# Transposing attention probabilities by a product with a diagonal of reciprocal sums

### Which function is being tuned?

```python
score = jnp.where(causal[None], score, -jnp.inf)
top_val, top_idx = lax.top_k(score, topk)
k_sel = k[b_ar, top_idx]
v_sel = v[b_ar, top_idx]
s = jnp.einsum('bqhd,bqkhd->bqhk', qb, k_sel).astype(jnp.float32) * (dh ** -0.5)
s = jnp.where(jnp.isfinite(top_val)[:, :, None, :], s, -jnp.inf)
p = jax.nn.softmax(s, axis=-1).astype(v.dtype)
return jnp.einsum('bqhk,bqkhd->bqhd', p, v_sel)
```

### What was edited?

The probabilities stay unnormalised. VectorE only takes the reciprocal of the row sums. ScalarE multiplies the identity by these reciprocals, one 128x128 diagonal matrix for each head of the item, kept in four pairs of buffers. TensorE makes an ordinary product of each block of probabilities with that diagonal, where it made a transpose; the result is the transposed and normalised block. A new semaphore, `inv_diag`, goes from ScalarE to TensorE, and back to VectorE for the reuse of the sums. Three of the buffers lie where other data of the mixer lay, so ScalarE waits once per layer for the convolution taps to be added.

```diff
--- before.py
+++ after.py
@@ -252,6 +252,10 @@
         pair_s = [[tile(spare, U_HI + 2 * b + i) for i in range(2)] for b in range(4)]
         early_s = [[spare[:, S * k + at:S * k + at + P * (i + 1)] for k, at in to]
                    for i, to in enumerate((((H_HI, 0), (H_HI, P)), ((H_HI + 1, 0), (H_HI + 1, 2 * P)), ((3 * KT, 0), (3 * KT + 1, 0))))]
+
+        inv_of = [[o[:, P * e:P * e + P] for e in range(2)] for o in (
+            view(11264, 2 * P), spare[:, (3 * KT + 7) * S:(3 * KT + 7) * S + 2 * P],
+            spare[:, (3 * KT + 7) * S + 2 * P:(3 * KT + 8) * S], spare[:, U_LO * S + 3328:U_LO * S + 3328 + 2 * P])]
 
         def pair_of(i):
 
@@ -356,6 +360,7 @@
         masked = sem("masked")
         s_mm, s_min, p_exp, p_norm, t_mm, t_set, pv_mm = (
             sem(n) for n in ("s_mm", "s_min", "p_exp", "p_norm", "t_mm", "t_set", "pv_mm"))
+        inv_diag = sem("inv_diag")
         o_rounded, o_ready = sem("o_rounded"), sem("o_ready")
         mem_sq, mem_v, mem_i, mem_n, mem_tr, gm_rounded, gm_ready = (
             sem(n) for n in ("mem_sq", "mem_v", "mem_i", "mem_n", "mem_tr", "gm_rounded", "gm_ready"))
@@ -686,11 +691,14 @@
                             values_half(n0 + c, c - C_V, u_hi, u_lo)
                     n = i - LAG
                     if 0 <= n < 16:
-                        pe.wait_ge(p_norm, s0 + n + 1)
+                        pe.wait_ge(inv_diag, 16 * l + n + 1)
                         for e in range(2):
                             if n:
                                 pe.wait_ge(t_set, t0 + 2 * (n - 1) + e + 1)
-                            transposes(t_mm, pair_of(n)[e], n % 4 + 1, T_BANK[e])
+                            for j in range(n % 4 + 1):
+                                ins = mm(bank[T_BANK[e]][:, j * P:(j + 1) * P], pair_of(n)[e][:, j * P:(j + 1) * P],
+                                         inv_of[n % 4][e], start=True, stop=True)
+                            ins.then_inc(t_mm, 1)
                     if n >= 5 and n % 4 == 1:
                         pv_pair(n // 4 - 1)
                     if i == 6:
@@ -1089,6 +1097,16 @@
 
                 s0, t0 = SCORES1 * l, TRANS1 * l
                 for i in range(16 + LAG + 3):
+                    n = i - 2
+                    if 0 <= n < 16:
+                        if n == 0:
+                            act.wait_ge(tap_added, ADDED * (l + 1))
+                        act.wait_ge(p_norm, s0 + n + 1)
+                        if n >= 4:
+                            act.wait_ge(t_mm, t0 + 2 * (n - 4) + 2)
+                        for e in range(2):
+                            ins = a(inv_of[n % 4][e], ident, ACT.Copy, scale=row_inv[2 * (n % 4) + e])
+                        ins.then_inc(inv_diag, 1)
                     n = i - LAG
                     if 0 <= n < 16:
                         c, t = n // 4, n % 4
@@ -1615,13 +1633,11 @@
                                 ALU.add, ALU.min, neg_max[2 * b + e])
                         ins.then_inc(s_min, 1)
                     if 1 <= i < 17:
-                        b, n = (i - 1) % 4, P * ((i - 1) % 4 + 1)
+                        b = (i - 1) % 4
                         v.wait_ge(p_exp, s0 + i)
-                        chain.done(v, nc.vector.reciprocal(small[:, 16 + 2 * b:18 + 2 * b], small[:, 8 + 2 * b:10 + 2 * b]))
-                        for e in range(2):
-                            p_ = pair_of(i - 1)[e][:, 0:n]
-                            ins = ts(p_, p_, row_inv[2 * b + e], None, ALU.mult)
-                        ins.then_inc(p_norm, 1)
+                        if i > 4:
+                            v.wait_ge(inv_diag, 16 * l + i - 4)
+                        nc.vector.reciprocal(small[:, 16 + 2 * b:18 + 2 * b], small[:, 8 + 2 * b:10 + 2 * b]).then_inc(p_norm, 1)
                     if i < len(LATE_ROUNDS):
                         top_rounds(rounds_before(C_V2 - 1) + sum(LATE_ROUNDS[:i]), rounds_before(C_V2 - 1) + sum(LATE_ROUNDS[:i + 1]))
                     if i == 2:
```

### What does the profiler show before the change?

The page is one execution under the profiler, slowest core; times in us unless marked ns, Lnnn a source line. Parts: engine busy times, 40 slices in busy tenths (PEclk is TensorE's granted clock), DMA queues, the critical chain, the costliest instruction groups (busy, mean ns, idle before and its releaser), DMA issues.

```text
span 3608.3 us, 46383 instructions
## 1 busy us (share of the span) xinstructions
PE 3539.0 (98%) x16438; PEld 2829.2 (78%) x16438; DVE 1981.3 (55%) x2900; ACT 1232.0 (34%) x1955; POOL 582.9 (16%) x404
## 2 busy tenths in 40 slices
PE   8999998999999999999899999999999999999998
PEld 6888775877887788877587788887878878888886
DVE  5444797555444644469755544456554455554444
ACT  4222355333222322235533322234432233432222
POOL 0000384211000300037420200040200011030002
PEclk9999999999999999999999999999999999999999
DMA  5332331323332333233133333232233323223331
GB/s 151 95 93 83 91 82 53 105 83 93 93 95 82 103 93 94 86 94 83 49 99 92 93 93 93 85 91 71 71 93 95 95 85 93 59 82 94 93 94 63
DMA packets 617237, 319.01 MB, mean 88 GB/s; under 512 B 12144, under 2 KB 615176, under 8 KB 617096
## 3 DMA queue, kind: packets, MB, share of 16 engines
q1 hardware_dynamic: 617096, 317.15, 30.4%
HBM read 314.75 MB, written 2.10 MB: 88 GB/s over the span
## 4 chain that ended last, share of the span: by engine, by line
PE 91%; DVE 3%; ACT 2%; POOL 2%; issue 1%; DMA 0%; POOLq 0%; DVEq 0%; SPq 0%; ACTq 0%
PE bank L484 27%; PE bank L486 27%; PE bank L485 27%; PE bank L592 2%; PE bank L594 1%; PE bank L593 1%; POOL mem L1868 1%; PE bank L578 1%; PE bank L766 1%; POOL mem L1869 1%; DVE w_lo L1304 1%; PE bank L802 1%; PE bank L828 1%; PE bank L574 1%; PE bank L860 0%
## 5 line engine op out<-in xcount | busy, mean ns | idle before, releaser
L948 ACT ACTIVATE w_hi<-raw 128x1024 fp32r<-128x1024 f32 x602 | 635.8, 1059 | 1642.1 <-PE bank L486 1640.9
L484 PE MATMUL bank<-u_hi,w_hi 128*128 128x512 f32 x2832 | 1139.3, 402 | 4.4 <-DVE u_lo L1308 2.0
L486 PE MATMUL bank<-u_hi,w_lo 128*128 128x512 f32 x2832 | 1121.2, 396 | 0.0
L485 PE MATMUL bank<-u_lo,w_hi 128*128 128x512 f32 x2832 | 1114.2, 393 | 0.0
L1304 DVE TENSOR_TENSOR w_lo<-raw,w_hi 128x1024 fp32r<-128x1024 f32 x602 | 799.1, 1330 | 553.1 <-ACT w_hi L948 552.8
L484 PEld LDWEIGHTS bank<-u_hi,w_hi 128*128 128x128 f32 x2832 | 532.1, 188 | 142.9 <-issue 12.8
L485 PEld LDWEIGHTS bank<-u_lo,w_hi 128*128 128x128 f32 x2832 | 532.3, 188 | 132.8 <-issue 6.2
L486 PEld LDWEIGHTS bank<-u_hi,w_lo 128*128 128x128 f32 x2832 | 532.0, 188 | 132.3
L484 PE MATMUL bank<-h_hi,w_hi 128*128 128x512 f32 (+1 forms) x1568 | 609.0, 388 | 2.7 <-DVE h_lo L1308 2.1
L486 PE MATMUL bank<-h_hi,w_lo 128*128 128x512 f32 (+1 forms) x1568 | 605.6, 386 | 0.0
L485 PE MATMUL bank<-h_lo,w_hi 128*128 128x512 f32 (+1 forms) x1568 | 602.9, 384 | 0.0
(11 more groups left out here) (232 smaller groups left out, 2850.5 us busy)
## 6 DMA issues: line engine op xcount, KB each, us to landing
raw<-in_w_in SPq DMA_DIRECT2D x96, 512.0 KB, 3.7
raw<-in_ffn_w_gate SPq DMA_DIRECT2D x88, 512.0 KB, 3.8
raw<-in_ffn_w_up SPq DMA_DIRECT2D x88, 512.0 KB, 3.8
raw<-in_ffn_w_down SPq DMA_DIRECT2D x64, 512.0 KB, 3.7
raw<-in_w_gate SPq DMA_DIRECT2D x44, 512.0 KB, 3.8
raw<-in_w_up SPq DMA_DIRECT2D x44, 512.0 KB, 3.8
raw<-in_w_out SPq DMA_DIRECT2D x32, 512.0 KB, 4.1
raw<-in_xa_wkv SPq DMA_DIRECT2D x32, 512.0 KB, 3.8
```

The source lines that it names most:

```text
L484: mm(o, w_hi[:, s, w], rhs_hi[:, r], start=k == order[0], stop=False)
L485: mm(o, w_hi[:, s, w], rhs_lo[:, r], start=False, stop=False)
L486: ins = mm(o, w_lo[:, s, w], rhs_hi[:, r], start=False, stop=k == order[-1])
L948: a(w_hi[:, p.slot, :], raw[:, p.slot, :], ACT.Copy).then_inc(rounded, 1)
```

### How long did it take before?

| what | value |
|---|---|
| time, median of 3 runs (lowest to highest) | 3610.52 us (3609.34 to 3610.81) |
| the profiled execution: its own time, and its span | 3610.18 us, 3608.3 us |
| TensorE (PE) busy, share of the span | 3539.0 us, 98% |
| weight loads (PEld) | 2829.2 us, 78% |
| VectorE (DVE) | 1981.3 us, 55% |
| ScalarE (ACT) | 1232.0 us, 34% |
| GpSimd (POOL) | 582.9 us, 16% |
| mean granted clock of TensorE, share of full speed | 0.994 |

### What was expected?

It took VectorE to bound the start of each layer's sparse attention and TensorE its second half. Terms of +3.8, -2 and about 0 gave +1.8 us per layer, +3.6 for both: 3614 us, range 3606 to 3622.

### Did it help?

The edit hardly moved the run time (+0.26%).

The changed kernel takes 3619.88 us (median of 10 runs, 3619.24 to 3620.81) against 3610.32 us before (median of 10 runs); the ratio is 1.0026, 95% interval 1.0017 to 1.0034. So it is slower by 9.6 us, or by 6 to 12 us over the interval.

The account below looks back on a forecast made before the run.

Parts of the forecast that it names:

- The price of the doubling: TensorE in sparse attention: a product priced at twice a transpose (0.136 us), 2.7 us more for a head pair's 20 blocks.
- The middle head pairs: Two middle head pairs per layer: TensorE needs 11.9 us where a pair took 10, +3.8 us together.
- The start: Start of each layer's sparse attention: TensorE's wait for VectorE ends earlier, doubled products run partly at half clock; -2 us.
- The last part: Last head pair of each layer, without scores: the added 2.7 us mostly fills waits of TensorE; about 0.
- ScalarE's price: 32 diagonal copies per layer: 0.42 us for two, 6.7 us for 16 pairs, fitting into ScalarE's idle time.
- The strongest way to the other side: VectorE sets the whole start: 7.7 - 3.8 = 3.9 us gained per layer, 3602.7 us; faster by over 0.2% got 0.09.

### Why was the prediction right on the direction and too small in size?

The prediction was 3614 us, in a range of 3606 to 3622: a loss of 3.6 us. Measured were 3619.88 us, a loss of 9.6. That is inside the range, but in the outcome (slower by over 0.2%) to which the prediction gave 0.31, not in the one to which it gave 0.60.

The main cause of the loss: a true f32 product of a 128x128 block is two TensorE instructions, a transpose is one. Replacing the transposes by products, and nothing else, took the kernel from 3610.3 to 3620.1 us, as much as the 9.6 us of the full change. The Trainium skill, Perfetto Trace Analysis, section Transposes, says that a logical transpose should be issued as a transpose and not as a standard matmul; this case's trace agrees, with 160 instructions per layer where there were 80.

The prediction cut a layer's sparse attention into a start, two middle head pairs and a last part, and added up their changes to 3.6 us for both layers. In the traces the two stages became 11.4 us longer (the rest of the kernel 1.2 shorter). Of the 7.7 us between 11.4 and 3.6, 4.9 lie in the start, 1.8 in the last part and 1.0 in the middle pairs: every term erred to the same side.

- *The price of the doubling was right.* The prediction took 2.7 us more for the 20 blocks of a head pair, from 0.136 us per transpose. After, 16 product instructions take 2.05 us (0.128 each) where 8 transposes took 1.09.
- *The middle head pairs were right.* Predicted 11.9 us each where they took about 10; measured 12.19 and 12.20 in both layers. That is +4.2 and +4.4 us per layer for the two, against +3.8 predicted. With products but without ScalarE's diagonals they took 12.2 and 11.6 us, +3.6 and +3.8 in the two layers, the predicted size. TensorE was busy for 9.20 of 10 us there, so added work had little gap to go into.
- *The start is the step that failed.* The prediction counted -2 us per layer in the start, as the balance of VectorE's relief and doubled products at half clock. Measured: +0.7 and +0.2. Over both layers this term was off by 4.9 us (0.7 + 0.2 + 4). The -2 was the whole relief and left nothing to pay for what was added: with transposes, without VectorE's multiplications and without diagonals, the start took 19.1 and 18.3 us in the two layers where it had taken 20.65 and 20.70. With products in place of those transposes it took 19.5 and 19.3; with the diagonals as well, 21.4 and 20.9. The doubled products in the first head pair's last two items run mostly at the half clock (granted 0.51 from 560 to 570 us): 2.90 and 2.80 us for 12 and 16 instructions that later take 1.60 and 2.05, where 6 and 8 single transposes had taken 1.51 and 1.97. The diagonals hold back the copies from PSUM that TensorE waits for: its two waits for them in the start are 1.50 and 2.21 us, and 0.91 and 1.63 without diagonals. Part of the difference is the clock (without diagonals 0.66 in the same stretch), and the trace without diagonals is of an execution of 3613.2 us, where that kernel's median is 3618.2; so how the loss divides between products and diagonals stays open.
- *The last part was off.* Predicted about 0; measured +0.25 in the first layer and +1.6 in the second. In the first layer of the kernel before, the clock had fallen there (0.87 from 600 to 610 us), which hides the cost. In the second layer, at full clock in every one of these traces, the part took 11.99 us with transposes, 12.49 with products and 13.55 with products and diagonals. So the doubled products mostly did fill waits there, as predicted; what the prediction lacked was ScalarE.
- *ScalarE's price was too low, and it was not free.* The prediction took 0.42 us for two copies of 128x128 from a row of copies out of PSUM; a pair of diagonals takes 0.68, so 10.9 us of ScalarE per layer and not 6.7. It said that they fit into idle time and put them at nothing. With transposes put back and the diagonals kept, ScalarE was busy for 9.94 of 10 us in one stretch and the kernel took 3612.0 us, against 3607.1 without diagonals. Beside products the medians show less: 3619.9 us with diagonals, 3618.2 without, a difference smaller than what the intervals can tell apart. But the traces show where they cost: in the start as above, and at full clock in the third head pair (12.20 us with them, 11.62 without) and in the last part (13.55, 12.49).
- *The strongest way to the other side* was that VectorE alone set the start, gave back 7.7 us there and left a gain of 3.9 us per layer. It fails on size: with VectorE's multiplications taken away and nothing added in their place, the start became only 1.6 and 2.4 us shorter in the two layers, and the whole kernel went only from 3610.3 to 3607.1 us.

What stays open: how the smaller parts, VectorE's gain of 2 to 3 us and ScalarE's cost of 2 to 5 us by the medians, divide. Their intervals overlap. The cost of the product does not depend on that: transposes changed to products cost 9.8, 11.2 and 7.9 us in the three settings of the other two engines.

### What carries over to other kernels?

Before folding a scale into a transpose, count instructions on the engine that binds: an f32 product with a diagonal is two where the transpose is one, and here taking 15.4 us of work per layer off VectorE bought back about 3 us in all (0 to 6.5 over the interval). Find what a stage that waits would wait for next; an engine's relief ends where the next engine, or a TensorE that has lost its clock, takes over. And price an operation from a row of the same form: same operands, same memory, not only the same shape.

### What did the runs show of the hardware?

A ScalarE copy of 128x128 out of PSUM takes 0.26 us in the changed kernel; the diagonal, a copy of the same shape from SBUF with a scale read per partition, takes 0.39. The Trainium skill, ScalarE: Activation LUTs, section What ACT_TABLE_LOAD costs, says that each per-partition operand read through a pointer adds about 93 ns; the trace agrees: a copy of 128x256 out of PSUM takes 0.37 us without and 0.46 with a scale per partition, 0.09 more. The rest of the 0.13 us between copy and diagonal is about what the source memory makes: copies of 128x512 without such a scale take 0.59 us out of PSUM and 0.62 from SBUF.
